# Copies of turned probabilities, decay tables, norm weights and the last rows put in another order in a two-block transformer kernel

## What was changed

It makes these moves, and leaves the arithmetic of the result as it is but for the order of some sums:

- The twelve small transfers of norm and convolution weights are issued by ScalarE's queue, ahead of its first squares, instead of by SyncE's behind the first weight piece. VectorE copies the turned weights after its first norm instead of ahead of it.
- The forget bound of the second block (a softmax over two rows) is cut into steps that stand between the conversions of the first feed-forward part, its reciprocal in two halves.
- In the state-space part the first two decay tables are masked ahead of the attention's low parts; the SiLU of Z stands ahead of the decays; the two state products and their copies come behind the first decay; the scaling of y stands ahead of low parts of weights.
- In the cross attention the four copies of turned probabilities stand ahead of the four ways out, with banks of their own; wo's piece jp waits for head jp alone, and two of the four weight conversions stand between the heads.
- Of the last eight rows of the second table VectorE takes 248, 250, 252, 254 and 255 instead of 250 and 254; the last half's sum, squares, scaling and store are done in two column halves.

The core of the diff:

```diff
+    V_DVE = (248, 250, 252, 254, 255)
     def on_pe(j):
-        return j >= LAG and not (j >= 256 and (j - LAG) % 4 == 2)
+        return j >= LAG and j - LAG not in V_DVE
...
# TensorE: state products behind decays(0); cross attention
         decays(0)
+        for g in range(2):
+            i = at_bank["st", g] = b67()
+            pe.wait_ge(*freed[i])
+            pe.wait_ge(S["xw"], 1)
+            pe.wait_ge(S["xt_out"], 5)
+            mm(bank[i], bn[:, g * 128:g * 128 + 128], xw[:, g * 512:g * 512 + 512], True).then_inc(pe.own, pe.mark("st_mm"))
+            freed[i] = (S["st"], g + 1)
...
-                    at_bank["pt", h] = ball()
+                    at_bank["pt", h] = b03()
...
-            i = at_bank["xo", h] = ball()
+            i = at_bank["xo", h] = b47()
...
-            accumulate("wo", jp, 4, oT, 2 * jp, "o_lo", 4)
+            accumulate("wo", jp, 4, oT, 2 * jp, "o_lo", jp + 1)
...
# ScalarE
         nc.scalar.dma_start(H[:, 1, :], A["x"][0, P:2 * P, :]).then_inc(S["x1"], 16)
+        for name, n in GAINS:
+            nc.scalar.dma_start(AR[col[name]:col[name] + n, 0:128],
+                                A[name][0].rearrange("(c p) -> c p", p=P)).then_inc(S["gains"], 16)
+        nc.scalar.dma_start(AR[0:48, 128:256], A["conv_w"][0].rearrange("k (c p) -> (k c) p", p=P)).then_inc(S["gains"], 16)
...
         nc.scalar.activation(bn, bank[at_bank["xt", 4]][:, 0:256], ACT.Copy).then_inc(S["xt_out"], 1)
+        act.wait_ge(S["z_out"], 4)
+        nc.scalar.activation(Z, Z, ACT.Silu).then_inc(S["z_silu"], 1)
...
         decays(0)
-        act.wait_ge(S["z_out"], 4)
-        nc.scalar.activation(Z, Z, ACT.Silu).then_inc(S["z_silu"], 1)
+        for g in range(2):
+            act.wait_ge(pe.own, pe.nth("st_mm", g + 1))
+            nc.scalar.activation(st[:, g * 512:g * 512 + 512], bank[at_bank["st", g]], ACT.Copy).then_inc(S["st"], 1)
...
+        for h in (1, 3):
+            act.wait_ge(pe.own, pe.nth("pt", h + 1))
+            nc.scalar.activation(pT[:, 2 * h:2 * h + 2, :], two(bank[at_bank["pt", h]]), ACT.Copy).then_inc(S["pT_a"], 1)
         for h in range(4):
-            if h % 2:
-                act.wait_ge(pe.own, pe.nth("pt", h + 1))
-                nc.scalar.activation(pT[:, 2 * h:2 * h + 2, :], two(bank[at_bank["pt", h]]), ACT.Copy).then_inc(S["pT_a"], 1)
             act.wait_ge(pe.own, pe.nth("xo", h + 1))
             nc.scalar.activation(oT[0][:, 2 * h:2 * h + 2, :], two(bank[at_bank["xo", h]]), ACT.Copy).then_inc(act.own, act.mark("o_hi"))
-        for _ in range(4):
+            if h < 2:
+                hi()
+        for _ in range(2):
             hi()
...
# VectorE
         def ffn(f):
+            bound = iter(()) if f else forget_bound()
             for i in range(NFF):
-                if f == 0 and i == 2:
-                    forget_bound()
                 lo()
+                if i >= 2:
+                    next(bound, None)
                 lo()
...
-            nc.vector.reciprocal(lt[:, 1, :], lt[:, 1, :]).then_inc(dve.own, dve.mark())
+            for a in (0, 256):
+                nc.vector.reciprocal(lt[:, 1, a:a + 256], lt[:, 1, a:a + 256]).then_inc(dve.own, dve.mark())
+                yield
...
+        prenorm("ffn1")
         dve.wait_ge(pe.own, pe.nth("gain_t", 1))
-        nc.vector.tensor_copy(PG[:, 0:n_rows1], bank[0][:, 0:n_rows1])
-        nc.vector.tensor_copy(PG[:, 112:160], bank[0][:, 112:160]).then_inc(S["pg"], 1)
-        prenorm("ffn1")
+        nc.vector.tensor_copy(PG[:, 0:n_rows1], bank[7][:, 0:n_rows1])
+        nc.vector.tensor_copy(PG[:, 112:160], bank[7][:, 112:160]).then_inc(S["pg"], 1)
...
+        lo()
+        masked(0)
+        masked(1)
         dve.wait_ge(S["da"], 1)
         nc.vector.tensor_tensor(wdec, wdec, dt[:, 0, :], ALU.mult).then_inc(dve.own, dve.mark("wdec"))
...
             if n >= 3 and n % 2 == 1:
+                scale_y(n // 2 - 1)
+                if n == 7:
+                    lo()
                 turn_y(n // 2 - 1)
         combine(3)
+        scale_y(3)
         lo()
...
+        for h in (0, 2):
+            dve.wait_ge(pe.own, pe.nth("pt", h + 1))
+            nc.vector.tensor_copy(pT[:, 2 * h:2 * h + 2, :], two(bank[at_bank["pt", h]])).then_inc(S["pT_d"], 1)
...
+        def finish_last():
+            dve.wait_ge(pe.own, pe.nth("v_mm", unit_done[15]))
+            dve.wait_ge(S["v_add"], len(dve_no))
+            dve.wait_ge(S["h2"], 2)
+            for q in range(2):
+                v = H[:, 1, 512 * q:512 * q + 512]
+                nc.vector.tensor_tensor(v, bank[6 + q], v, ALU.add).then_inc(S["out_sum"], 1)
+            dve.wait_ge(act.own, act.nth("ssq", 2 * NORM["final"] + 2))
+            nc.vector.tensor_tensor(ssq[:, 1:2], scr[0][0][:, 0:1], scr[0][0][:, 1:2], ALU.add).then_inc(dve.own, dve.mark())
+            dve.wait_ge(dve.own, dve.n)
+            mean_sq("final", 1, msq[:, 1:2], ssq[:, 1:2], D)
+            dve.wait_ge(S["rstd"], 2 * NORM["final"] + 2)
+            dve.wait_ge(S["row1"], 48)
+            for q in range(2):
+                c = slice(512 * q, 512 * q + 512)
+                nc.vector.scalar_tensor_tensor(out=H[:, 1, c], in0=H[:, 1, c], scalar=rs[:, 1:2], in1=GB[:, 1, c],
+                                               op0=ALU.mult, op1=ALU.mult).then_inc(S["out_n"], 1)
```

More of the change, by code:

```diff
@@ L509, in pe_program @@
         pe.wait_ge(S["gains"], 16 * 12)
-        nc.tensor.transpose(bank[0][:, 0:n_rows1], AR[0:n_rows1, 0:128], ident[0:n_rows1, 0:n_rows1])
-        nc.tensor.transpose(bank[0][:, 112:160], AR[0:48, 128:256], ident[0:48, 0:48]).then_inc(pe.own, pe.mark("gain_t"))
-        freed[0] = (S["pg"], 1)
+        nc.tensor.transpose(bank[7][:, 0:n_rows1], AR[0:n_rows1, 0:128], ident[0:n_rows1, 0:n_rows1])
+        nc.tensor.transpose(bank[7][:, 112:160], AR[0:48, 128:256], ident[0:48, 0:48]).then_inc(pe.own, pe.mark("gain_t"))
+        freed[7] = (S["pg"], 1)
         turn(XN, "ffn1", "xn", 2 * PRE["ffn1"] + 2, ball)
@@ L641, in pe_program @@
         accumulate("w_out", 0, 8, catA, 0, "catA", 2)
[L643 to L649, removed]
         def decays(n):
@@ L720, in pe_program @@
         wait_warm(0, 3)
-        for _ in product(tile2, 4, TURN["xa"], ball, "xq_mm", 0, lambda j: (S["xq"], j + 1)):
+        for _ in product(tile2, 4, TURN["xa"], b03, "xq_mm", 0, lambda j: (S["xq"], j + 1)):
             pass
@@ L724, in pe_program @@
             for hp in range(2):
-                i = at_bank["xs", half, hp] = ball()
+                i = at_bank["xs", half, hp] = b47()
                 pe.wait_ge(*freed[i])
@@ L1055, in item @@
                 ins = mm(bank[4 + 2 * half + nb], diag[nd % 8], spots[s][:, nb * 512:nb * 512 + 512], lead,
-                         (j - LAG) % 128 == 127)
+                         j - LAG in (127, max(pe_no)))
             ins.then_inc(pe.own, pe.mark("v_mm"))
@@ L1126, in ffn @@
             for i in range(NFF):
-                if f == 0 and i == 2:
+                if f == 0 and i == 3:
                     act.wait_ge(S["lb_max"], 1)
@@ L1255, in act_program @@
         hi()
-        for g in range(2):
-            act.wait_ge(pe.own, pe.nth("st_mm", g + 1))
-            nc.scalar.activation(st[:, g * 512:g * 512 + 512], bank[at_bank["st", g]], ACT.Copy).then_inc(S["st"], 1)
         def decays(n):
@@ L1502, in finish @@
         def finish(h):
-            square("final", h, H[:, h, :], ssq[:, h:h + 1], S["out_sum"], h + 1)
+            if h == 0:
+                square("final", 0, H[:, 0, :], ssq[:, 0:1], S["out_sum"], 1)
+                return
+            act.wait_ge(act.own, act.nth("ssq", 2 * NORM["final"] + 1))
+            for q in range(2):
+                act.wait_ge(S["out_sum"], 2 + q)
+                ins = nc.scalar.activation(JA[:, 512 * q:512 * q + 512], H[:, 1, 512 * q:512 * q + 512], ACT.Square,
+                                           accum_out=scr[0][0][:, q:q + 1])
+            ins.then_inc(act.own, act.mark("ssq"))
         def item(j):
@@ L1593, in ffn @@
         def ffn(f):
+            bound = iter(()) if f else forget_bound()
             for i in range(NFF):
-                if f == 0 and i == 2:
-                    forget_bound()
-                lo()
+                lo()
+                if i >= 2:
+                    next(bound, None)
                 lo()
@@ L1723, in dve_program, with masked @@
                 attention_low(j)
-        lo()
+        def masked(n):
+            c, h0 = n // 4, 8 * ((n // 2) % 2) + 4 * (n % 2)
+            dve.wait_ge(pe.own, pe.nth("dec_mm", n - 1))
+            for r in range(4):
+                ins = nc.vector.tensor_scalar(Mb[n % 2][:, r, :], tri_gt, adt[:, c, h0 + r:h0 + r + 1], None, ALU.mult)
+            ins.then_inc(S["mb"], 1)
+        lo()
+        masked(0)
+        masked(1)
         dve.wait_ge(S["da"], 1)
@@ L1732, in dve_program @@
             attention_low(j)
[L1734 to L1739, removed]
         def within(n):
```

(23 more changed lines are left out.)

## The computation

```python
def first_block(x, mem, ...):
    h = x
    f = swiglu(rmsnorm(h, ffn1_pre_g), ffn1_w_gu, ffn1_w_down)      # 1024 -> 2 x 2816 -> 1024
    h = h + 0.5 * rmsnorm(f, ffn1_post_g)
    m = hybrid_mixer(rmsnorm(h, mix_pre_g), w_in, ..., w_out)       # attention and state space
    h = h + rmsnorm(m, mix_post_g)
    c = memory_cross_attention(rmsnorm(h, xa_pre_g), rmsnorm(mem, mem_g), xa_wq, xa_wkv, xa_wo)
    h = h + rmsnorm(c, xa_post_g)
    f = swiglu(rmsnorm(h, ffn2_pre_g), ffn2_w_gu, ffn2_w_down)
    return h + 0.5 * rmsnorm(f, ffn2_post_g)

# state space, per chunk of 128 tokens, 16 heads of 64, 2 groups:
#   lmat = exp(segment sums of adt);  y_diag = (cb * lmat * dt) @ x
#   states = b @ (decay * x);         y_off  = (c @ state) * exp(a_cs)
#   y = rmsnorm((y_diag + y_off + d_skip * x) * silu(z)) by group, then @ w_out

def memory_cross_attention(h, mem_n, wq, wkv, wo):                  # 4 heads of 256
    q = h @ wq
    k, v = jnp.split(mem_n @ wkv, 2, axis=-1)
    p = jax.nn.softmax(q @ k.T / math.sqrt(256))                    # by heads
    return (p @ v) @ wo

def second_block(x, ...):
    lower_bounds = jnp.cumsum(jax.nn.softmax(hgrn_lb_logits, axis=0), axis=0)
    x = x + (attention and recurrence branches, gated) @ w_out
    x = x + peer_layer(rms_norm(x, norm_ffn_g), ...)   # 8 heads x top 16 rows of two expert tables
    return rms_norm(x, norm_final_g)
```

## The kernel as it stood

| what | value |
|---|---|
| median of 3 runs | 1719.8 us |
| profiled execution, its own time | 1723.01 us |
| its span in the profile | 1721.8 us |
| granted TensorE clock, mean | 0.988 |
| TensorE busy | 1529.2 us (89%) |
| VectorE busy | 1035.6 us (60%) |
| ScalarE busy | 647.9 us (38%) |
| GpSimd busy | 551.6 us (32%) |

### Its profile

One profiled execution on the slowest core, in us unless ns is written; L12 is line 12 of the kernel. 1 busy time (PEld: TensorE's weight loads), 2 busy tenths in 40 slices (PEclk: granted clock), 3 DMA queues, 4 the chain that ended last, 5 costly groups with the idle time before them and its releaser, 6 DMA issues.

```text
span 1721.8 us, 21003 instructions
## 1 busy us (share of the span) xinstructions
PE 1529.2 (89%) x8370; PEld 1130.9 (66%) x8370; DVE 1035.6 (60%) x1787; ACT 647.9 (38%) x1032; POOL 551.6 (32%) x607
## 2 busy tenths in 40 slices
PE   6899999999989899999999998999777777777776
PEld 6899889898869679998899987654222222222222
DVE  4554455478555365455464468776666677767653
ACT  4444442768335254444474533322122112111211
POOL 1000000221000000000001006777777776777773
PEclk9999999999999899999999999999999999999999
DMA  7455545333335245556553458999999999999996
GB/s 258 153 186 179 183 145 183 114 108 106 125 123 173 61 146 184 194 174 171 160 172 98 149 170 299 405 393 412 411 412 412 411 412 411 413 412 412 411 412 280
DMA packets 205947, 431.99 MB, mean 251 GB/s; under 512 B 20757, under 2 KB 126362, under 8 KB 205850
## 3 DMA queue, kind: packets, MB, share of 16 engines
q0 software_dynamic: 73728, 268.47, 39.0%
q1 hardware_dynamic: 129690, 159.99, 28.9%
q10 hardware_dynamic: 2432, 2.19, 0.4%
HBM read 429.55 MB, written 1.05 MB: 250 GB/s over the span
## 4 chain that ended last, share of the span: by engine, by line
PE 47%; POOL 14%; DMA 13%; DVE 12%; ACT 8%; issue 6%; SPq 0%; ACTq 0%; DVEq 0%; POOLq 0%
PE ps L382 46%; POOL GS L2259 8%; DVE WL L1554 5%; ACT WH L1096 4%; DMA GS<-in_peer_u_dram,AR 4%; POOL RAW L2259 3%; DMA GS<-in_peer_v_dram,AR 3%; DMA RAW<-in_peer_u_dram,AR 3%; POOL AR L2259 2%; DMA RAW<-in_peer_v_dram,AR 2%; DVE GS L2097 1%; DMA AR<-in_peer_v_dram,AR 1%; DMA LB<-in_peer_v_dram,AR 1%; DVE AR L1604 1%; DVE AR L1738 0%
## 5 line engine op out<-in xcount | busy, mean ns | idle before, releaser
L1554 DVE TENSOR_TENSOR WL<-RAW,WH 128x2048 fp32r<-128x2048 f32 x145 | 332.8, 2296 | 256.8 <-ACT WH L1096 256.5
L382 PE MATMUL ps<-XH,WH 128*128 128x256 f32 (+1 forms) x1448 | 421.2, 291 | 14.6 <-DVE WL L1554 9.1
L382 PE MATMUL ps<-XL,WH 128*128 128x256 f32 (+1 forms) x1448 | 411.7, 284 | 0.0
L382 PE MATMUL ps<-XH,WL 128*128 128x256 f32 (+1 forms) x1448 | 411.6, 284 | 0.0
L382 PE MATMUL ps<-GS,AR 128*128 128x512 f32 x584 | 281.2, 608 | 75.6 <-DMA GS<-in_peer_v_dram,AR 70.2
L1096 ACT ACTIVATE WH<-RAW 128x2048 fp32r<-128x2048 f32 x136 | 260.0, 1911 | 199.7 <-PE ps L382 197.3
L382 PEld LDWEIGHTS ps<-XH,WH 128*128 128x128 f32 x1448 | 280.5, 194 | 30.0 <-DVE WL L1554 19.4
L382 PEld LDWEIGHTS ps<-XL,WH 128*128 128x128 f32 x1448 | 280.5, 194 | 2.5 <-issue 2.4
L382 PEld LDWEIGHTS ps<-XH,WL 128*128 128x128 f32 x1448 | 280.3, 194 | 0.0
L382 PEld LDWEIGHTS ps<-GS,AR 128*128 128x128 f32 x584 | 100.4, 189 | 251.9 <-issue 217.7
L2147 POOL TENSOR_TENSOR small<-small 128x1 f32<-128x1 f32 x28 | 16.0, 571 | 757.5 <-DVE small L1558 757.5
(11 more groups left out here) (307 smaller groups left out, 2058.2 us busy)
## 6 DMA issues: line engine op xcount, KB each, us to landing
RAW<-in_ffn_w_gu_dram SPq DMA_DIRECT2D x44, 1024.0 KB, 5.2
RAW<-in_w_in_dram SPq DMA_DIRECT2D x39, 1024.0 KB, 5.3
RAW<-in_ffn_w_down_dram SPq DMA_DIRECT2D x22, 1024.0 KB, 4.9
RAW<-in_w_out_dram SPq DMA_DIRECT2D x12, 1024.0 KB, 4.9
RAW<-in_xa_wkv_dram SPq DMA_DIRECT2D x8, 1024.0 KB, 5.4
RAW<-in_w_peer_q_dram SPq DMA_DIRECT2D x8, 1024.0 KB, 5.5
RAW<-in_xa_wq_dram SPq DMA_DIRECT2D x4, 1024.0 KB, 6.8
RAW<-in_xa_wo_dram SPq DMA_DIRECT2D x4, 1024.0 KB, 4.8
```

The lines of the kernel that those rows point to most:

```text
L382: return nc.tensor.matmul(out_, lhsT, rhs, start=start, stop=stop, skip_group_check=True)
L1554: nc.vector.tensor_tensor(conv(1, k, kt), v, conv(0, k, kt).bitcast(F32), ALU.subtract).then_inc(S["lo"], 1)
```

## On the chip

The edit saved 1.2% of the run time.

The kernel takes 1700.71 us (median of 6 runs, 1698.95 to 1705.27) against 1721.87 us (6 runs, 1717.95 to 1725.88) for the kernel before: ratio 0.9878, 95% interval 0.9856 to 0.99. That is about 21 us, inside the range of 1695 to 1709 us.

What follows compares the result with a forecast made beforehand. TensorE was taken to set the pace up to the expert stage, gathers of expert rows the end. Terms 2.5 + 4 + 3.5 + 7.5 + 1.3 = 18.8 us, about 18 kept, gave 1702 us, range 1695 to 1709.

Steps and rivals of the forecast that it cites:

- five places: Start, forget bound, state-space part, cross attention and end: 2.5, 4, 3.5, 7.5 and 1.3 us, together 18.8 us.
- the start: Start of the kernel: norm ahead of the copy of norm weights, first products expected 2.5 us earlier, an estimate.
- the forget bound: Forget bound on VectorE, with a reciprocal of 3.36 us: in two halves between weight pieces it should fit, saving about 4 us.
- the cross attention: Cross attention, the largest term: all copies first, and wo needing only the first head, save 7.5 us.
- one move that it counted as a gain: State-space part: SiLU of Z no longer between the first two decays, counted with the moved masks as 3.5 us together.
- the two ends that it gave: Cross attention: wo's products wait until 591 us before; with all copies first, four ways out end at 583.1 us.
- The step that failed: Forget bound: TensorE's longest wait for a converted weight piece is 4.4 us, from which about 4 us was expected.
- the twelve issues of small transfers: Start: issues handed to ScalarE's queue, delaying its squares by about as many issues of 0.3 to 0.45 us.
- The state-space part: State-space part: TensorE waits 7.4 us for decay products; moving masks and the SiLU of Z takes 3.5 us back.
- The end: End of the kernel: the sum moves little; halved sum, square and store save 1.3 us.
- The way to the other side that the prediction named: ScalarE's wait for wo's second piece stalls wo, twelve issues delay the start: gains cancelled, 1724 us; chance of slower 0.02.

## Looking back

### Why the prediction was right, and what its terms were worth

The prediction gave 1702 us, from 18.8 us of savings in five places; the kernel takes 1700.71 us against 1721.87 us. The sign and the places were right, and the whole lies within the range, in part by luck: the terms for the start, the forget bound and the cross attention were too small by 7.2 us together, one move that it counted as a gain was a loss, and a cost of 2.4 us was not foreseen. The figures below are how much earlier than before VectorE starts its conversions of weight pieces (145 of them, in one order in both kernels), and how that changes over a stretch.

**Main cause: the cross attention, 9.2 to 10.5 us, not 7.5.** Before, TensorE went from head to head behind the copies of probabilities and the split of outputs: 1.16, 2.00, 1.17 and 1.49 us of waits between the four ways out and wo, 5.8 us together, in the chain of waits. Its granted clock fell from 1.00 to 0.76 and then to 0.50 (1.2 GHz) on the way, so that the four ways out (probabilities times values, one for each head) took 2.01, 2.01, 2.41 and 3.80 us, and the products with wo 17.96 us:

```profile
578.13 2.01 PE ps L382 x8
...
582.13 2.41 PE ps L382 x8
...
590.99 17.96 PE ps L382 x72
```

With all copies first the same 104 products run in 23.54 us without a wait, at 1.00. The waits (5.8 us), the ways out (10.23 to 7.19 us) and wo (17.96 to 16.35 us) add up to 10.5 us. With this part alone put into the kernel before, the kernel took 1713.66 us against 1722.61 us, ratio 0.9938 (interval 0.9917 to 0.996), and its conversions moved by 10.45 us. With the copies first but wo waiting for all heads again, 8.7 us of it were left. In another run whose program here was that of the kernel before, the clock came back sooner: wo took 16.59 us and the stretch 1.3 us less. So the part is worth 9.2 to 10.5 us. The prediction had 7.5 us, though the two ends that it gave, 591 and 583.1 us, lie 7.9 us apart. It took 2.01 us for each way out, where the four took 7.19 us together, and it counted the slow clock of the last way out but not that of wo behind it, which cost 0.2 us in one run and 1.6 us in the other.

**The forget bound: 7.0 us, not 4.** The step that failed was to take TensorE's longest wait for a weight piece, 4.4 us, for the whole price. Behind that wait the granted clock was 0.50, then 0.82, and 48 products took 8.37 us. With ten idle products (whose result nothing uses) in the same wait and nothing shortened, the clock stayed at 1.00, the 48 took 6.04 us, and all that followed came 2.3 us earlier. In another run whose program here was that of the kernel before, the 48 took 7.92 us, so the clock is worth 1.9 to 2.3 us and the bound 6.6 to 7.0 us. The Trainium skill, "TensorE: Matmul & The Clock Gate", section "What's actually happening", says that an idle TensorE is gated to 1.2 GHz and that work lifts the gate again; the 0.50 behind the wait and the 1.00 with idle products in it agree.

**The start: 3.7 us (3.1 to 3.9 over all runs), not 2.5.** The prediction named the right cause, the norm ahead of the copy of the turned weights, and charged the twelve issues of small transfers to the start as a delay. They did delay the norm, by 1.6 us, but it was done at 11.6 us even so, when the weights had only just landed. With the twelve transfers put back on SyncE's queue, the second conversion started at 19.63 us against 19.84 us: moving them to ScalarE's queue gave nothing. They landed at 11.1 to 11.3 us either way.

**The state-space part: 3.0 us in the profiled pair, 4.4 to 4.5 in three more runs, against 3.5.** The size was near, the path was not: the prediction took the saving from TensorE's wait for the decay products. TensorE still waits 6.5 us for the decay products, where it waited 7.4. The masks that were moved away had taken 6.63 us for eight instructions beside GpSimd's three products on 1,024 elements, and 1.65 us where they stand now; in their old place stand the conversion of a weight piece, 3.38 us instead of 2.29, and the first four decay products, 4.42 us instead of 1.13, which TensorE waits for. So the part fell 2.1 us behind at first, of which 1.5 us varied between runs of the same program: three more runs did not lose them, and gained 4.4 to 4.5 us over the whole part. Two more runs of the program before took 0.4 and 1.2 us longer for it than the trace used here. The gain came later: 4.4 us between the 66th and the 70th conversion, where the scaling of y now stands ahead of the conversion that it followed, and 0.7 us ahead of the cross attention; no run took these two apart from the rest. The SiLU of Z ahead of the decays, which the prediction counted as a gain, cost about 1.4 us: with it alone put back behind the first decay the part took 145.7 us against 147.1 to 147.2 us in those three runs. TensorE's wait ahead of the first y products was then 2.53 us instead of 3.55, and the granted clock in the 4 us behind it 1.00 instead of 0.57 to 0.65. The Trainium skill, "SBUF — State Buffer", section "Who interferes with whom", says that a VectorE instruction with two inputs in SBUF contends with a GpSimd instruction that reads SBUF, over a pair of ports that is locked and not shared out. The 4.42 us agree with it, and no run here separates it from other causes.

**Not foreseen: 2.4 us given back** at the second feed-forward part. The change takes the two state products out of the ring of the four upper PSUM banks, which shifts the first bank of that part: it became the last of the four banks through which the activations are turned there. So the first product waited 2.97 us for all low parts instead of 1.40 us, and the clock was 0.58 behind it. With the ring stepped on by two in the kernel after and nothing else, the wait was 1.40 us again and the 2.4 us were kept; with the cross attention's part alone nothing was given back. The cross attention's net gain of 8.0 us therefore looks closer to the predicted 7.5 than its step deserves: an underestimate of 3 us met a loss that was not in the sum.

**The end: 1.43 us, near the predicted 1.3, by another split.** The prediction let the sum move little and took all from halving it, its square and the store. From the last dot product to the sum's start 13.68 us became 12.87, and from there to the end 7.30 became 6.68: the halves gave 0.62 us, and 0.81 us came ahead of the sum. The stage of gathers ahead of it (512 gathers, each of one row for each of 128 tokens) took 1.8 us longer in the profiled run; in the other traces it takes 655.0 to 661.1 us from the first to the last dot product of the experts, against 656.3 before and 658.1 after, so this is no effect of the change that these runs can show.

The way to the other side that the prediction named, ScalarE stalled by the second piece of wo between the heads, did not come: TensorE has no wait in those 104 products.

### What to carry to other kernels

Price a wait of TensorE with what its clock does behind it: look at the granted clock of the stretch after the wait, and count the products that ran at 1.2 GHz (here 1.9 to 2.3 of the bound's 7 us, and 0.2 to 1.6 us of the products with wo). When a change moves a use from one ring of buffers to another, follow the ring to the next stage: which buffer comes first there, and what frees it. And where two engines slow each other, moving one instruction out of the way puts the next one into it; ask whether that one is waited for. Where a term is a microsecond or two, look at a second run of the same program before it is called measured: the state-space part came out as 3.0 us in one run and 4.4 to 4.5 us in three others.

### What the runs showed of the hardware

TensorE's granted clock fell not only behind the wait of 4.4 us but behind waits of 1.2 to 2.0 us that followed each other with 2 us of products between them: in the cross attention before it was 1.00 from 577 to 582 us, 0.76 to 585 us and 0.50 to 590 us. In the state-space part a wait of 3.55 us left 0.60 from 419 to 423 us in the run with the transfers on SyncE's queue, and one of 2.53 us, in the run with the SiLU put back, left 1.00. Twelve small transfers issued from ScalarE's queue behind one load of the input, the last at 5.67 us, had landed at 11.26 us; from SyncE's queue behind a weight piece of 1 MB, the last issued at 5.84 us, at 11.07 us.
